# A mixture-of-experts router that works on groups of four token tiles

### What does this kernel compute?

```python
SEQ, D_MODEL, N_EXPERTS, EC_CAPACITY = 2048, 1024, 16, 2

def rms_norm(x, g):
    y = x * lax.rsqrt(jnp.mean(x * x, axis=-1, keepdims=True) + 1e-6)
    return y * g

x = x + merged @ w_out                     # end of the mixer block
h = rms_norm(x, norm2_g)                   # (1, 2048, 1024)
# expert_choice_moe(h, w_router, w1, w3, w2):
aff = softmax(h @ w_router, axis=-1)       # w_router: 1024 x 16
gates, idx = top_k(swapaxes(aff, 1, 2), 256)
xin = gather(h, idx)                       # 256 tokens for each expert
hid = silu(xin @ w1) * (xin @ w3)
y = (hid @ w2) * gates                     # scattered back, added to x
```

### What was edited?

The order of the work is in groups of four tiles. The eight products of a group hold 128x16 of the router matrix as the stationary operand and 512 tokens as the moving one, so the logits come out as 16x512; they are copied to SBUF and transposed back to 128 x (4 x 16) with four small transposes. One Sqrt and one Exp serve a group. VectorE evicts the second half of each tile's transposes, ScalarE the first. The loops over tiles are unrolled. The stage's inputs, outputs and neighbours stay as they are. The diff, without the list of semaphores:

```diff
@@ -279,9 +279,11 @@
     b.x2_in = put("x2_in", [RT, D])
     b.x2_square = put("x2_square", [D])
     b.h2_t = put("h2_t", [RT, D])
-    b.h2_turned = put("h2_turned", [2, KT, P])
-    b.r_stat = put("r_stat", [RT, 8])
-    b.expo = put("expo", [2, E])
+    b.h2_turned = put("h2_turned", [2, KT, CH])
+    b.r_stat = put("r_stat", [7, TILES])
+    b.logits = put("logits", [2, CH])
+    b.shifted = put("shifted", [2, TT, E])
+    b.expo = put("expo", [2, TT, E])
     at[0] = phase + 4 * 8192
 
 
...
@@ -1114,23 +1119,33 @@
 
 def tensor_router(pe, b, s):
 
-    with pe.Fori(0, TILES // RT) as i:
-        for n in range(RT + 1):
-            if n < RT:
-                pe.wait_ge(s.h2_ready, i * RT + (n + 1))
-
-                pe.wait_ge(s.turned2_free, i * (2 * RT) + max(2 * n - 2, 0))
+    for g in range(NCH + 1):
+        for n in range(TT):
+            tile = g * TT + n
+            if g < NCH:
+                pe.wait_ge(s.h2_ready, tile + 1)
+                if tile >= 2:
+                    pe.wait_ge(s.turned2_act, tile - 1)
+                    pe.wait_ge(s.turned2_dve, tile - 1)
                 for h in range(2):
                     for k in range(4):
-                        mm = pe.transpose(b.main[2 * (n % 2) + h][:, k * P:(k + 1) * P], b.h2_t[:, n, (4 * h + k) * P:(4 * h + k + 1) * P], b.ident)
+                        mm = pe.transpose(b.main[2 * (n % 2) + h][:, k * P:(k + 1) * P], b.h2_t[:, tile % RT, (4 * h + k) * P:(4 * h + k + 1) * P], b.ident)
                     mm.then_inc(s.turned2_full, 1)
-            if n >= 1:
-                j = n - 1
-                pe.wait_ge(s.turned2_free, i * (2 * RT) + (2 * j + 2))
-                pe.wait_ge(s.expo_ready, i * RT + max(j - 1, 0))
+            if n == 0 and g:
+                pe.wait_ge(s.turned2_act, g * TT)
+                pe.wait_ge(s.turned2_dve, g * TT)
+                if g > 1:
+                    pe.wait_ge(s.logits_copied, g - 1)
                 for k in range(KT):
-                    mm = pe.matmul(b.aux[j % 2][:, 0:E], b.h2_turned[:, j % 2, k, :], b.w_router[:, k, :], start=k == 0, stop=k == KT - 1)
+                    mm = pe.matmul(b.aux[0][0:E], b.w_router[:, k, :], b.h2_turned[:, (g - 1) % 2, k, :], start=k == 0, stop=k == KT - 1)
                 mm.then_inc(s.logits_full, 1)
+            if n == 2 and g:
+                pe.wait_ge(s.logits_copied, g)
+                if g > 1:
+                    pe.wait_ge(s.shifted_ready, g - 1)
+                for t in range(TT):
+                    mm = pe.transpose(b.aux[1][:, t * E:(t + 1) * E], b.logits[0:E, (g - 1) % 2, t * P:(t + 1) * P], b.ident[0:E, 0:E])
+                mm.then_inc(s.logits_turned, 1)
 
 
 def tensor_convolution(pe, b, s):
@@ -1439,26 +1454,41 @@
 
 def scalar_router(act, b, s):
 
-    with act.Fori(0, TILES // RT) as i:
-        for n in range(RT + 2):
-            if n < RT:
-                act.wait_ge(s.rows_in[n], i * 16 + 16)
-                act.wait_ge(s.r_ssq, i * RT + n)
-                act.activation(b.x2_square, b.x2_in[:, n], ACT.Square, accum_out=b.r_stat[:, n, 0:1]).then_inc(s.r_ssq, 1)
-                act.wait_ge(s.r_ms, i * RT + (n + 1))
-                act.activation(b.r_stat[:, n, 2:3], b.r_stat[:, n, 1:2], ACT.Sqrt).then_inc(s.r_sqrt, 1)
-            if 1 <= n <= RT:
-                j = n - 1
-                for h in range(2):
-                    act.wait_ge(s.turned2_full, i * (2 * RT) + (2 * j + h + 1))
-                    act.wait_ge(s.logits_full, i * RT + max(j - 1, 0))
-                    act.activation(b.h2_turned[:, j % 2, 4 * h:4 * h + 4, :], b.main[2 * (j % 2) + h].rearrange("p (k c) -> p k c", k=4), ACT.Copy
-                                   ).then_inc(s.turned2_free, 1)
-            if n >= 2:
-                j = n - 2
-                act.wait_ge(s.nbias_ready, i * RT + (j + 1))
-                act.wait_ge(s.aff_ready, i * RT + max(j - 1, 0))
-                act.activation(b.expo[:, j % 2, :], b.aux[j % 2][:, 0:E], ACT.Exp, bias=b.r_stat[:, j, 5:6], accum_out=b.r_stat[:, j, 6:7]).then_inc(s.expo_ready, 1)
+    def square(tile):
+        act.wait_ge(s.rows_in[tile % RT], 16 * (tile // RT + 1))
+        if tile:
+            act.wait_ge(s.r_ssq, tile)
+        act.activation(b.x2_square, b.x2_in[:, tile % RT], ACT.Square, accum_out=b.r_stat[:, 0, tile:tile + 1]).then_inc(s.r_ssq, 1)
+
+    def root(g):
+        act.wait_ge(s.r_ms, g + 1)
+        act.activation(b.r_stat[:, 2, g * TT:(g + 1) * TT], b.r_stat[:, 1, g * TT:(g + 1) * TT], ACT.Sqrt).then_inc(s.r_sqrt, 1)
+
+    for n in range(TT):
+        square(n)
+    root(0)
+    for g in range(NCH + 1):
+        for n in range(TT):
+            tile = g * TT + n
+            if g < NCH:
+                act.wait_ge(s.turned2_full, 2 * tile + 1)
+                if n == 0 and g > 1:
+                    act.wait_ge(s.logits_full, g - 1)
+                act.activation(b.h2_turned[:, g % 2, 0:4, n * P:(n + 1) * P], b.main[2 * (n % 2)].rearrange("p (k c) -> p k c", k=4), ACT.Copy
+                               ).then_inc(s.turned2_act, 1)
+            if g < NCH - 1 and n < 2:
+                square((g + 1) * TT + 2 * n)
+                square((g + 1) * TT + 2 * n + 1)
+            if g < NCH - 1 and n == 1:
+                root(g + 1)
+            if n == 2 and g:
+                act.wait_ge(s.logits_full, g)
+                act.activation(b.logits[0:E, (g - 1) % 2], b.aux[0][0:E], ACT.Copy).then_inc(s.logits_copied, 1)
+            if n == 3 and g:
+                act.wait_ge(s.shifted_ready, g)
+                if g > 2:
+                    act.wait_ge(s.aff_ready, g - 2)
+                act.activation(b.expo[:, (g - 1) % 2], b.shifted[:, (g - 1) % 2], ACT.Exp).then_inc(s.expo_ready, 1)
 
 
 def scalar_convolution(act, b, s):
@@ -1703,7 +1733,7 @@
     dve.tensor_copy(b.ones_b, b.ones_f).then_inc(s.cast_done, 1)
     dve.tensor_copy(b.lower_b, b.lower_f).then_inc(s.cast_done, 1)
     dve.tensor_copy(b.same_b, b.same_f).then_inc(s.cast_done, 1)
-    dve.wait_ge(s.aff_ready, TILES)
+    dve.wait_ge(s.aff_ready, NCH)
     dve.tensor_copy(b.aff_halves.rearrange("p h (e t) -> p h e t", e=E), b.aff.rearrange("p e (h t) -> p h e t", h=2)).then_inc(s.cast_done, 1)
     done(dve.tensor_copy(b.bits3, b.bits_f))
     done(dve.memset(b.kept4, 0.0))
@@ -1945,31 +1975,60 @@
 
 def vector_router(dve, b, s, done, link):
 
+    def mean(g):
+        r = b.r_stat[:, :, g * TT:(g + 1) * TT]
+        dve.wait_ge(s.r_ssq, g * TT + TT)
+        dve.tensor_scalar(r[:, 1], r[:, 0], 1.0 / D, 1e-6, ALU.mult, ALU.add).then_inc(s.r_ms, 1)
+
+    def rows(g):
+        r = b.r_stat[:, :, g * TT:(g + 1) * TT]
+        dve.wait_ge(s.r_sqrt, g + 1)
+        done(dve.reciprocal(r[:, 3], r[:, 2]))
+        for n in range(TT):
+            slot = (g * TT + n) % RT
+            if g * TT + n >= RT:
+                dve.wait_ge(s.rows_out[slot], 16 + (32 * NCH if slot < 4 else 0))
+                dve.wait_ge(s.turned2_full, 2 * (g * TT + n - RT) + 2)
+            dve.scalar_tensor_tensor(out=b.h2_t[:, slot], in0=b.x2_in[:, slot], scalar=r[:, 3, n:n + 1], in1=b.g2_row, op0=ALU.mult, op1=ALU.mult
+                                     ).then_inc(s.h2_ready, 1)
+
+    def shift(g):
+        r = b.r_stat[:, :, g * TT:(g + 1) * TT]
+        logits = b.aux[1][:, 0:TT * E].rearrange("p (t e) -> p t e", t=TT)
+        dve.wait_ge(s.logits_turned, g + 1)
+        if g > 1:
+            dve.wait_ge(s.expo_ready, g - 1)
+        done(dve.tensor_reduce(r[:, 4], logits, AX.X, ALU.max))
+        dve.tensor_tensor(b.shifted[:, g % 2], logits, r[:, 4].unsqueeze(2).to_broadcast([P, TT, E]), ALU.subtract).then_inc(s.shifted_ready, 1)
+
+    def share(g):
+        r = b.r_stat[:, :, g * TT:(g + 1) * TT]
+        dve.wait_ge(s.expo_ready, g + 1)
+        done(dve.tensor_reduce(r[:, 5], b.expo[:, g % 2], AX.X, ALU.add))
+        done(dve.reciprocal(r[:, 6], r[:, 5]))
+        dve.tensor_tensor(b.aff[:, :, g * TT:(g + 1) * TT].rearrange("p e t -> p t e"), b.expo[:, g % 2],
+                          r[:, 6].unsqueeze(2).to_broadcast([P, TT, E]), ALU.mult).then_inc(s.aff_ready, 1)
+
+    mean(0)
     dve.wait_ge(s.g2_in, 16)
-    with repeat(dve, TILES // RT, [(link, 3 * RT)]) as i:
-        for n in range(RT + 3):
-            if n < RT:
-                r = b.r_stat[:, n]
-                dve.wait_ge(s.r_ssq, i * RT + (n + 1))
-                dve.tensor_scalar(r[:, 1:2], r[:, 0:1], 1.0 / D, 1e-6, ALU.mult, ALU.add).then_inc(s.r_ms, 1)
-                dve.wait_ge(s.r_sqrt, i * RT + (n + 1))
-                done(dve.reciprocal(r[:, 3:4], r[:, 2:3]))
-                dve.wait_ge(s.rows_out[n], i * 16 + (32 * NCH if n < 4 else 0))
-                dve.scalar_tensor_tensor(out=b.h2_t[:, n], in0=b.x2_in[:, n], scalar=r[:, 3:4], in1=b.g2_row, op0=ALU.mult, op1=ALU.mult
-                                         ).then_inc(s.h2_ready, 1)
-            if 2 <= n <= RT + 1:
-                j = n - 2
```

(36 more changed lines are left out.)

### Where does the old version spend its time?

How to read it: one execution, slowest core, us unless ns; L and a number is a source line. 1 busy time by engine, 2 the same in 40 slices (tenths; PEclk the granted TensorE clock), 3 DMA queues, 4 the chain that set the end, 5 groups by cost and what they waited for, 6 DMA issues and landing times.

```text
span 3682.4 us, 49276 instructions
## 1 busy us (share of the span) xinstructions
PE 3249.6 (88%) x17134; PEld 2655.7 (72%) x17134; DVE 1847.5 (50%) x2641; ACT 1399.5 (38%) x2016; POOL 280.8 (8%) x400
## 2 busy tenths in 40 slices
PE   4658888888678769999999999756999999999997
PEld 1347777777422468878788788656999999999996
DVE  6336565656302233443433434356666666666774
ACT  3343233333134222332322323543444454444654
POOL 1100000000000010010000100100000010000021
PEclk7879999999859769999999999657999999999998
DMA  3652324242377553353442532613676666667895
GB/s 118 245 210 78 130 79 132 80 131 77 101 225 191 173 215 97 111 176 96 144 144 96 195 97 94 227 66 121 200 212 215 197 204 212 207 200 233 302 299 182
DMA packets 162039, 599.43 MB, mean 163 GB/s; under 512 B 18990, under 2 KB 19566, under 8 KB 156574
## 3 DMA queue, kind: packets, MB, share of 16 engines
q1 hardware_dynamic: 114352, 406.26, 33.9%
q0 software_dynamic: 47568, 191.59, 16.1%
HBM read 495.01 MB, written 104.86 MB: 163 GB/s over the span
## 4 chain that ended last, share of the span: by engine, by line
PE 73%; DMA 9%; DVE 7%; issue 6%; ACT 3%; POOL 1%; POOLq 0%; SPq 0%; DVEq 0%; ACTq 0%
PE psum L838 21%; PE psum L840 21%; PE psum L839 21%; DMA fft_c<-in_fft_tables_dram 2%; PE psum L1175 1%; DMA hT_scratch<-h_stage 1%; PE psum L1155 1%; PE psum L1163 1%; PE psum L1169 1%; DMA acc_scratch<-x_res 1%; DMA piece<-br_scratch 1%; PE psum L1026 1%; PE psum L1132 1%; ACT w_hi L1191 1%; DMA decay<-in_decay_dram 1%
## 5 line engine op out<-in xcount | busy, mean ns | idle before, releaser
L1501 DVE TENSOR_TENSOR w_lo<-w_raw,w_hi 128x1024 fp32r<-128x1024 f32 x664 | 811.9, 1224 | 718.2 <-ACT w_hi L1191 709.2
L1191 ACT ACTIVATE w_hi<-w_raw 128x1024 fp32r<-128x1024 f32 x664 | 698.1, 1052 | 374.5 <-PE psum L840 349.7
L838 PE MATMUL psum<-h_lo,w_hi 128*128 128x512 f32 x1408 | 565.9, 402 | 66.5 <-DVE h_lo L1601 35.5
L838 PE MATMUL psum<-xin_lo,w_hi 128*128 128x256 f32 x2048 | 582.7, 285 | 9.1 <-DVE w_lo L1501 7.5
L840 PE MATMUL psum<-xin_hi,w_lo 128*128 128x256 f32 x2048 | 582.0, 284 | 0.0
L839 PE MATMUL psum<-xin_hi,w_hi 128*128 128x256 f32 x2048 | 579.5, 283 | 0.0
L839 PE MATMUL psum<-h_hi,w_hi 128*128 128x512 f32 x1408 | 561.8, 399 | 0.0
L840 PE MATMUL psum<-h_hi,w_lo 128*128 128x512 f32 x1408 | 561.1, 398 | 0.0
L838 PEld LDWEIGHTS psum<-xin_lo,w_hi 128*128 128x128 f32 x2048 | 389.2, 190 | 10.4 <-DVE w_lo L1501 7.7
L839 PEld LDWEIGHTS psum<-xin_hi,w_hi 128*128 128x128 f32 x2048 | 389.1, 190 | 0.6
L840 PEld LDWEIGHTS psum<-xin_hi,w_lo 128*128 128x128 f32 x2048 | 388.0, 189 | 0.0
(11 more groups left out here) (316 smaller groups left out, 4452.4 us busy)
## 6 DMA issues: line engine op xcount, KB each, us to landing
w_raw<-in_moe_blocks_dram SPq DMA_DIRECT2D x380, 512.0 KB, 4.1
w_raw<-in_p_blocks_dram SPq DMA_DIRECT2D x260, 512.0 KB, 3.5
piece<-br_scratch POOLq DMA_DIRECT2D x30, 512.0 KB, 5.9
hT_scratch<-h_stage POOLq DMA_DIRECT2D x5, 2048.0 KB, 13.1
h_raw<-hT_scratch POOLq DMA_DIRECT2D x20, 512.0 KB, 6.0
piece<-hT_scratch POOLq DMA_DIRECT2D x20, 512.0 KB, 8.6
x_in<-in_x_dram POOLq DMA_DIRECT2D x16, 512.0 KB, 5.3
decay<-in_decay_dram POOLq DMA_DIRECT2D x8, 1024.0 KB, 9.3
```

The costliest lines, as they stand in the source:

```text
L838: pe.matmul(o, a[0], c[1], start=first, stop=False)
L1191: act.activation(b.whi[slot], b.raw[slot], ACT.Copy).then_inc(s.hi_ready, 1)
L1501: dve.tensor_tensor(b.wlo[slot], b.raw[slot], b.whi[slot].bitcast(F32), ALU.subtract).then_inc(s.w_ready, 1)
```

### What were the times without the change?

| | |
|---|---|
| time, median of 3 | 3687.67 us (3686.16 to 3689.72) |
| the profiled execution's own time | 3683.98 us |
| its span in the profile | 3682.4 us |
| TensorE (PE) busy, whole span | 3249.6 us, 88% |
| VectorE (DVE) busy | 1847.5 us, 50% |
| ScalarE (ACT) busy | 1399.5 us, 38% |
| first Square of the router starts | 2351.89 us |
| last affinity write starts | 2445.99 us |

### What happened to the run time?

Change in run time: -0.33%.

| | before | after |
|---|---|---|
| median of 12 executions each | 3687.36 us | 3674.47 us |
| range | 3679.80 to 3691.59 | 3667.53 to 3682.66 |
| ratio, with its 95% interval | | 0.9967 (0.9957 to 0.9978) |
| span of the profiled execution | 3682.4 us | 3673.4 us |
| router stage: from the load of the g2 row to the end of the last affinity write | 2345.64 to 2446.76, 101.1 us | 2350.09 to 2437.66, 87.6 us |

The kernel is 0.33% faster, where about 15 us slower was forecast (3702 us). The stage lost 13.5 us, and the medians differ by 12.9 us. The profiled execution of after reached the stage 4.4 us later, behind the transfers of the merge stage, which the change doesn't touch; so its span shows only 9 us of the gain. Over all profiled executions of this document that start varies from 2342.95 to 2351.03 us.

What follows compares the result with a forecast made beforehand. TensorE was taken to bound the router at a 0.50 clock, where the new order buys nothing. Terms 16 + 4 + 3 - 6.5 made it about 16 us slower, or 3703 us; predicted 3702 us, range 3668 to 3708.

Steps and rivals of the forecast that it cites:

- TensorE bounds the router at a clock of 0.50: Router stage: TensorE is the bound, busy 19.99 of 20 us at a granted clock of 0.50, 1.2 GHz.
- At 0.50 the new operand order buys nothing: Router products: 16 wide passes cost 13.3 us a group against about 13.7 now, however few weight loads are left.
- The clock stays at 0.50: Router's new products: expected at 0.50, as in 20 us of wide convolution passes; slower by over 0.2% had chance 0.57.
- If a faster clock comes, the wide products bring it: Router products: the wide moving operand might lift the clock to 1.00, as it is in the convolution loop.
- Grouping adds 16 us of waits on TensorE's path: Router, four groups: 2.5 us for group-end eviction and scaling plus 1.5 us for logits' copy and small transposes, each group.
- 4 at the start and 3 at the end: Router's ends: four tiles squared before the first Sqrt, 4 us; last group's products and softmax standing alone, 3 us more.
- the refill of 6.5 us: Between the router's two loop passes: TensorE is busy 0.58 us of 7; this goes away, saving about 6.5 us.
- The rows' waits: Each group's end: TensorE awaits VectorE's last eviction and scaling of the next group's first row tile, estimated 2.5 us.
- The logits' copy: After each group's wide products: the logits' copy and four small transposes add 1.5 us on TensorE's path.
- ScalarE's work: Router, ScalarE: the fewer Sqrt, Exp and table loads are off the path; no time counted for them.
- If the clock rises, about 3667 us: Router at clock 1.00: products 6.7 us a group, transposes halve; strongest rival. Faster by over 0.2% had chance 0.31.
- if it rises in the products alone, about 3686: Router: a clock that rises only within the products gives about 3686 us; within 0.2% had chance 0.12.

### Why was the prediction wrong?

The forecast was 3702 us, about 15 us slower; the kernel took 3674.5 us and was 0.33% faster.

**The main cause: TensorE's clock in the router's products went from 0.50 (1.2 GHz) towards 1.00 (2.4 GHz).** Before, the whole router ran at 0.50; after, the stretch from its first transpose to its last ran at 0.82, with 0.80 to 1.00 in the products. The products' busy time fell from 54.9 to 31.6 us and that of the unchanged transposes from 31.0 to 22.3 us. With the products of the changed kernel reading 64 partitions in place of 128, which leaves out half of the contraction and changes nothing else, the clock was 0.50 in them, they took 54.6 us, and the kernel took 3695.9 us against 3683.7 of before run beside it, a ratio of 1.0023 (1.0011 to 1.0035).

Point by point:

- *TensorE bounds the router at a clock of 0.50.* Right for the kernel before, where it was busy 82.5 of 89.1 us.
- *At 0.50 the new operand order buys nothing, since 16 passes of 512 columns cost 13.3 us a group against 13.7 in the old order.* Right: the version from 64 partitions took 13.8 us a group, and the old order put back into the groups took 13.67.
- *The clock stays at 0.50.* This is the step that failed. It rested on one stretch of the convolution, 20 us of wide float32 products from 64 partitions at 0.50. The convolution's loop, at 1.00, and the 128 partitions of the new products were named against it and got the smaller chance. In the router, too, wide products from 64 partitions left the clock at 0.50, and the same products from 128 raised it: the stretch that the forecast leaned on was unlike the new products in the one property that decided here. The two stretches of the convolution differ in the same way. In its loop the products of 64 partitions come in pairs, one from partitions 0 to 63 and one from 64 to 127, which run side by side, and a third product reads all 128:

```profile
1140.21 0.69 PE L1163 MATMUL psum<-fft_in,fft_c 64*128 64x512 f32 x1
1140.21 0.69 PE L1164 MATMUL psum<-fft_in,fft_c 64*128 64x512 f32 x1
```

- *What the Trainium skill says of it.* The page "TensorE: Matmul & The Clock Gate" of the Trainium skill, section "What's actually happening", says that the throttled state is the default and that activity releases the throttle. By that rule the products of the changed kernel lift the clock, and the trace agrees (0.80 to 1.00). By the share of busy time alone it would have risen in two other places, and there the traces differ from the rule: TensorE was busy 19.99 of 20 us in the old router, most of it beside weight loads (19.75 us), and 13.8 of 13.8 us in the products from 64 partitions, both at 0.50. The measurement decides.
- *If a faster clock comes, the wide products bring it.* Incomplete, and this is the smaller part of the miss. With the old products put back, the transposes of the first four tiles, before any product, ran at 0.72, and 16 of them took 1.94 us where eight took 1.97 before. Section "Part 4: PE-mode transpose" of the same page of the Trainium skill says that the full clock does not engage for transposes; this trace shows that it does when several tiles are transposed in a row, and the measurement decides. Before, no more than two tiles were transposed in a row, all others stood between products with a 128x128 stationary operand and 16 moving columns, and the clock never rose.
- *Grouping adds 16 us of waits on TensorE's path (2.5 us a group for the next rows, 1.5 for the logits), 4 at the start and 3 at the end, and the refill of 6.5 us goes: 16.5 us in all.* Right in its sum, and partly by luck. TensorE's busy time in the stretch fell by 27.3 us and the stage by 13.5, so waits, start and end took 13.8 us more; with the 1.9 us of the small transposes that is 15.7. But the terms were off both ways. The rows' waits were 2.72, 2.19 and 2.19 us, 7.1 where 10 were forecast, as there are three such steps between four groups. The start came 3.1 us later and the end, apart from products, was 2.3 us longer (the last group's logits' copy is in it), near the estimates. The logits' copy was forecast too cheap: its waits and the small transposes took 10.5 us where 6 were forecast. TensorE waited 3.05 and 4.12 us there, because ScalarE, which takes its queue in order, had two squares, a root, an eviction and once a table load ahead of the copy. With the squares moved beside the products these waits fell to 0.7 us and the stage from 87.6 to 82.2 us. So a term that the forecast put off the path, ScalarE's work, was on it.
- *If the clock rises, about 3667 us; if it rises in the products alone, about 3686.* The mechanism of the first is right, but neither sum comes out of the forecast's own terms. From 3687.7 us, 16.5 are added, the products lose 54.9 - 4 x 6.7 = 28.1 and the transposes half of 31.0: that gives 3676 us for the products alone and 3661 with the transposes. So even the weaker form of this case was a gain, and not a draw. Measured was 3674.5. The full case didn't come, since the granted clock was 0.82 on average and not 1.00: it fell in the waits between the groups (eight transposes took 1.09 us ahead of a wait of 2.19 us and 1.97 behind it), and the second group's products ran their first 3.4 us at 0.50.

Why not the other parts of the change: with the old operand order put back alone the ratio to before was 0.9990 (0.9979 to 1.0001), so grouping, one Sqrt and one Exp a group and the unrolled loops come to little by themselves, even with the transposes partly at the raised clock; with all evictions on ScalarE it was 0.9967, the same as with half of them on VectorE; with the wide products cut into pieces of 128 columns, four times as many weight loads, it was 0.9962.

Two things stay open. What grouping alone is worth with no help from the clock was not isolated. And by which property of 128 partitions the clock is raised was not tried beyond the one step from 128 to 64.

### What carries over to other kernels?

Where TensorE is busy and its granted clock is 0.50, count a rewrite of its products at both clocks, since the operand order can decide which is granted: at 0.50 in its products this one was worth nothing, and its whole gain was the clock. Take the clock of the new form from a stretch of the same kernel that is like it in partitions too, counting products that run side by side together, and not only in width and in how busy it is. When work is grouped, look at what an in-order engine has queued ahead of the short copy that TensorE waits for, and put it beside the long products.

### What did the hardware show that was not expected?

- Wide float32 products with only 16 stationary columns raised the clock to 0.80 to 1.00 from 128 partitions, and left it at 0.50 for all of 13.8 us from 64. In the convolution, 20 us of wide products from 64 partitions had 0.50, and the loop, where pairs of them fill 128 partitions, had 1.00.
- Cutting a 512-column product into four of 128 left the last group at 1.00: 7.15 us for 64 passes, against 7.03 us for 16 passes. Over the stretch the clock was 0.78 in that version and 0.82 with the products uncut.
- With the old operand order in groups of four tiles, the transposes of the first four tiles raised the clock by themselves (0.72 over their 6.2 us), and in the products behind them, with a 128x128 stationary operand and 16 moving columns, it was back at 0.50 although TensorE stayed busy, 13.50 of 13.50 us.
